# Feed-forward stages: each remainder tile's 256-column product directly behind its rounded tile's 512-column product

## What was changed

In `multiply_wide`, which only the feed-forward stages call, the two loops over a block's tiles become one. The wait for `s_wlo` moves from between the two rows of products to the block's start. Nothing else is changed; the number of products and their operands stay.

```diff
             hi, lo = tile_of(whi, s, k), tile_of(wlo, s, k)
             pe.wait_ge(s_whi, b + 1)
+            pe.wait_ge(s_wlo, b + 1)
             for j in part or range(k):
                 t = k0 + j
                 if need:
                     need(t)
                 pe.matmul(acc, hi[:, j, :], x[:, t, :, :], start=start and j == 0, stop=False)
-            pe.wait_ge(s_wlo, b + 1)
-            for j in part or range(k):
-                mm = pe.matmul(acc[:, T:2 * T], lo[:, j, :], x[:, k0 + j, 0, :], start=False,
+                mm = pe.matmul(acc[:, T:2 * T], lo[:, j, :], x[:, t, 0, :], start=False,
                                stop=stop and j == k - 1)
             if j == k - 1:
                 mm.then_inc(s_blk, 1)
```

## The computation

```python
D_MODEL = 1024; SEQ = 256; D_FF = 2816; FFN_RES_SCALE = 0.5

def swiglu(x, w_gate, w_up, w_down):
    return (jax.nn.silu(x @ w_gate) * (x @ w_up)) @ w_down

# in each of 2 layers, twice (before and behind the mixer):
h = h + FFN_RES_SCALE * swiglu(rms_norm(h, norm), gate, up, down)
```

## Where the time went without the edit

| | before |
|---|---|
| median of 3 runs | 1065.91 us |
| profiled execution, its own time | 1065.55 us |
| its span in the profile | 1063.7 us |
| granted TensorE clock, mean | 0.995 |
| PE (matmul) busy | 1050.4 us, 99% |
| PEld (weight load) busy | 944.8 us, 89% |
| DVE busy | 792.3 us, 74% |
| ACT busy | 611.4 us, 57% |
| line 217 (512 columns) in the chain that ended last | 45% |
| line 220 (256 columns) in the chain that ended last | 24% |

### One profiled run, no edit

The page is one execution under the profiler, slowest core; times in us unless marked ns, Lnnn a source line. Parts: engine busy times, 40 slices in busy tenths (PEclk is TensorE's granted clock), DMA queues, the critical chain, the costliest instruction groups (busy, mean ns, idle before and its releaser), DMA issues.

```text
span 1063.7 us, 18486 instructions
## 1 busy us (share of the span) xinstructions
PE 1050.4 (99%) x6678; PEld 944.8 (89%) x6678; DVE 792.3 (74%) x1137; ACT 611.4 (57%) x980; POOL 51.1 (5%) x70
## 2 busy tenths in 40 slices
PE   9999999999999999999999999999999999999997
PEld 8888888899998998888888888888999998888886
DVE  6788776679868878887666888776699578888653
ACT  6555554468976665555445665543456756656541
POOL 0200011100000000000111000011100000000011
PEclk9999999999998999999999999999999999999999
DMA  8866775549644656667755666685566446667671
GB/s 250 213 195 193 211 205 162 156 124 259 175 114 125 200 156 191 189 194 206 208 158 159 196 196 189 197 218 165 146 169 165 120 127 200 190 195 204 188 200 40
DMA packets 369283, 190.14 MB, mean 179 GB/s; under 512 B 5920, under 2 KB 368704, under 8 KB 369232
## 3 DMA queue, kind: packets, MB, share of 16 engines
q1 hardware_dynamic: 368976, 188.89, 63.0%
q0 software_dynamic: 256, 0.59, 0.3%
HBM read 187.86 MB, written 1.07 MB: 178 GB/s over the span
## 4 chain that ended last, share of the span: by engine, by line
PE 94%; ACT 3%; DVE 2%; issue 1%; DVEq 0%; ACTq 0%
PE psum L217 45%; PE psum L220 24%; PE psum L201 7%; PE psum L205 7%; PE psum L202 6%; PE psum L1898 1%; ACT whi L185 1%; PE psum L1523 1%; DVE wlo L190 1%; PE psum L966 0%; DVE arena L1195 0%; PE psum L956 0%; PE psum L883 0%; PE psum L939 0%; PE psum L957 0%
## 5 line engine op out<-in xcount | busy, mean ns | idle before, releaser
L190 DVE TENSOR_TENSOR wlo<-raw,whi 128x1024 fp32r<-128x1024 f32 (+1 forms) x324 | 416.9, 1305 | 76.1 <-ACT whi L185 74.7
L185 ACT ACTIVATE whi<-raw 128x1024 fp32r<-128x1024 f32 (+1 forms) x324 | 354.0, 1113 | 35.0 <-PE psum L205 26.3
L217 PE MATMUL psum<-xn,whi 128*128 128x512 f32 x1408 | 354.3, 393 | 0.5 <-DVE xn L307 0.5
L217 PEld LDWEIGHTS psum<-xn,whi 128*128 128x128 f32 x1408 | 253.4, 189 | 46.7 <-issue 0.6
L220 PEld LDWEIGHTS psum<-xn,wlo 128*128 128x128 f32 x1408 | 192.4, 190 | 13.8
L220 PE MATMUL psum<-xn,wlo 128*128 128x256 f32 x1408 | 196.9, 282 | 0.0
L217 PE MATMUL psum<-hid,whi 128*128 128x512 f32 x704 | 171.8, 391 | 0.0
L217 PEld LDWEIGHTS psum<-hid,whi 128*128 128x128 f32 x704 | 128.1, 189 | 24.0
L201 PE MATMUL psum<-xn,whi 128*128 128x256 f32 x480 | 122.1, 292 | 0.9 <-ACT whi L185 0.9
L202 PE MATMUL psum<-xn,whi 128*128 128x256 f32 x480 | 118.9, 285 | 0.0
L510 ACT ACTIVATE arena<-arena 128x256 f32<-128x256 f32 x88 | 36.8, 419 | 112.4 <-DVE arena L574 112.4
(11 more groups left out here) (230 smaller groups left out, 873.1 us busy)
## 6 DMA issues: line engine op xcount, KB each, us to landing
raw<-in_ffn_gate SPq DMA_DIRECT2D x88, 512.0 KB, 3.9
raw<-in_ffn_up SPq DMA_DIRECT2D x88, 512.0 KB, 3.9
raw<-in_ffn_down SPq DMA_DIRECT2D x64, 704.0 KB, 4.6
raw<-in_hyb_w_in SPq DMA_DIRECT2D x36, 512.0 KB, 4.9
raw<-in_dif_w_qkv SPq DMA_DIRECT2D x24, 512.0 KB, 4.5
raw<-in_hyb_w_out SPq DMA_DIRECT2D x16, 512.0 KB, 4.7
raw<-in_dif_w_o SPq DMA_DIRECT2D x8, 512.0 KB, 4.1
hid<-cs_rows SPq DMA_DIRECT2D x4, 512.0 KB, 6.9
```

What stands on the lines that cost most here:

```text
L185: act.activation(whi[:, s, 0:k * P], raw[:, s, 0:k * P], ACT.Copy).then_inc(s_whi, 1)
L190: dve.tensor_tensor(wlo[:, s, 0:k * P], raw[:, s, 0:k * P], whi[:, s, 0:k * P].bitcast(F32), ALU.subtract).then_inc(s_wlo, 1)
L217: pe.matmul(acc, hi[:, j, :], x[:, t, :, :], start=start and j == 0, stop=False)
```

## A guess before measuring

TensorE, busy for 99% of the span, was taken to bound the kernel, so its added waits lengthen the run: 1.2 + 4.8 + 0.7 + 0.9 = 7.6 us, giving 1073.5 us, range 1069.5 to 1077.

## Timing with the edit

The edit cost 0.93% of the run time.

| | before | after |
|---|---|---|
| median | 1066.60 us (4 runs, 1065.07 to 1067.41) | 1076.29 us (4 runs, 1074.70 to 1078.21) |
| ratio to before | 1 | 1.0093, 95% interval 1.0077 to 1.0108 |
| profiled execution, its own time | 1065.55 us | 1078.21 us |
| its span | 1063.7 us | 1076.4 us |
| granted TensorE clock, mean | 0.995 | 0.994 |

The change makes the kernel slower by 0.9%. A second series of the changed kernel gave 1073.54 us beside 1067.13 us: a ratio of 1.0058, interval 1.0035 to 1.0080. The execution that was profiled first is the slowest of its four, 1.9 us over their median, so its trace shows rather more loss than the medians do.

What follows compares the result with a forecast made beforehand.

Steps and rivals of the forecast that it cites:

- heads of the parts: Where the wide row used to hide the remainder's making, TensorE now waits; the four terms sum to 7.6 us.
- Start of the first stage: First block of the first stage: TensorE waits for all of `wlo`, which takes 1.23 us; +1.2 us.
- First down block of four stages: Where the down product begins: remainder ends near 135.3, TensorE starts at about 134.15; +1.2 us each, +4.8 us.
- Second block of the third stage: Block starts near 570.6; its `wlo`, first of three in 4.04 us, ends near 571.35; +0.7 us.
- Second block of the fourth stage: Last stage's second block: the same wait as in the third stage, by the timeline about +0.9 us.
- The second stage: Behind the hybrid mixer: its remainders are ready, so no wait was counted.
- The loops: Steady loops: no effect expected; a block takes 2.79 us from start to start, 349 ns a pair.
- some 5 us ahead of their blocks: Steady loops: remainder copies are finished this early, so the earlier wait is free there.
- 0.35 us for one pair: A part of a single tile, already in the new order: 570.68 - 570.33 = 0.35 us, the same as 349 ns.
- its rival: In all pairs: alternation saves 4 ns over 2112 pairs, 8.4 us, giving about 1065 us; within 0.2% had chance 0.06.

## Review

### Why the prediction was right, and what it did not see

The change puts each tile's 256-column remainder product directly behind its 512-column product, and for that TensorE must wait for a block's remainder tiles at the block's start.

**The main cause: the head waits.** The forecast said that the loss would come from the heads of the parts, where the row of wide products used to hide the making of the remainder. That is what happened: TensorE stopped seven times for a block's remainder tiles, and nearly all of the loss is these stops. With the wait moved alone and the two rows kept, the kernel took 1.0070 times the time of before (1.0042 to 1.0098), +7.5 us; the change itself measured 1.0093 (1.0077 to 1.0108) and, in a second series, 1.0058 (1.0035 to 1.0080). With the alternation nearly alone (the first two block pairs of each down part and the first pair of each stage left in two rows, one wait of 0.5 us left), the ratio was 1.0005 (0.9990 to 1.0019).

**The forecast's sum of the waits was 7.6 us; the trace of the kernel with the wait alone shows 9.2 us.** By terms:

- Start of the first stage: forecast 1.2, measured 1.31 us.
- First down block of four stages: forecast 1.2 each, measured 1.37. The arrival of the remainder was read rightly (it is finished 1.12 us behind the old start of the block); left out was the time from there to the first product, 0.25 us. Some 0.08 us more at each of these blocks, which no term had, goes with a slower start of the stream: in the changed kernel the first pair of products behind a stop takes 0.42 us and not 0.35.
- Second block of the third stage: forecast 0.7, measured 1.26 us. Here the step was wrong: one row showed three remainder copies in 4.04 us, and the forecast took a third of it, 1.35 us, for the first. It takes 1.77 us and the others 1.21. With the true length the first remainder is finished 1.11 us behind the old start of the block, and the first product comes 0.15 us later. The first copy runs beside GpSimd's sums, the others don't. The Trainium skill, "SBUF — State Buffer", section "SBUF: two separate sides", says that a VectorE operation with two SBUF inputs and a GpSimd operation that reads SBUF exclude one another from a shared port pair. The trace agrees: 1762 ns beside the sum, 1212 ns without. So do all seven traces of this case: 42 remainder copies began while this sum ran, and each ended 1.08 to 1.09 us behind the sum's end, whether 0.2 or 0.7 us of the sum were left, as if it had waited for it. The merged row of a timeline hides such a difference; the single durations were to be had.
- Second block of the fourth stage: forecast 0.9, measured 0.84 us.
- The second stage has no wait for a remainder at its start, as said.

**The loops: right in that no wait appears there, wrong in that the order is free of any effect.** The reason given for the first was too strong: the remainders were said to be finished some 5 us ahead of their blocks. In the trace of before they are finished 1.0 to 4.5 us ahead in the gate and up loops and 1.2 to 5.4 us in the down loops, which is still enough. For the second, the forecast read 0.35 us for one pair at a place where the new order already ran, and called it the same as 349 ns. In truth there are two rates, 346.7 and 353.3 ns a pair; a row in steps of 0.01 us can't tell them apart. Over one stage (528 pairs) the first saves about 1.2 us and the second costs about 2.3 us. The forecast named this doubt as its rival, with 4 ns a pair and 8.4 us, and allowed for it in either direction. Both directions are real, 2.5 ns a pair on the quick side and 4.1 ns on the slow one; what it did not think of is that both occur in one kernel and change from stage to stage and from execution to execution. In the profiled execution of the changed kernel two stages were quick and two slow, +2.1 us together against the kernel with the wait alone; in a second profiled execution three of four were slow and it took 1081.25 us. Over the 12 runs with the alternation nearly alone this about cancels (+0.5 us, between -1 and +2).

**The time.** 1073.5 us was forecast, 1076.29 measured in the first series and 1073.54 in the second. The nearness of the last is partly luck: the waits in the trace were 1.6 us larger than forecast, and the rates of the loops, left out of the sum, move one execution by some microseconds either way.

**What stays open.** What makes the two rates isn't known. The clock doesn't: the granted clock is 1.00 (2.4 GHz) in a quick and in a slow stretch of one trace, with the same DMA traffic (196 and 197 GB/s). A stage's code doesn't, since the same stage had either. A long stop doesn't, since with the head blocks in two rows the down parts went slow in all four stages with no stop, and in a kernel with a stop added ahead of each pair of gate and up blocks 16 of 44 stretches behind a stop of over 0.15 us were quick. The runs show only that the rate holds as long as the stream runs on, and that it may change at a wait or where blocks in two rows come between.

### What to carry to other kernels

A wait that costs nothing in the steady loop has to be priced at each head, where the producer is queued behind the end of the part before; here four heads of one kind were 5.5 of 9.2 us. Taking one such wait away can bring out the next, which it had hidden: with the first down block's wait gone, 0.7 us appeared at the third, whose remainder is finished 0.67 us behind the start of its block in the trace of before. And before one row of a few records is taken for "the same", ask for the period over many blocks: 1% of a pair, below the row's resolution, was worth some microseconds here.

### What the runs showed of the hardware

- A stream of weight loads and products of 512 and 256 columns in turn ran at one of two rates, 1040 or 1060 ns for three pairs. The rate held for 40 blocks and more, and was seen to change only at a wait or where other products came between. Eight wide and then eight narrow products always took 2793.3 ns a block, in every stage of two traces. With the same weights and columns, order alone moved the mean of a gate and up pair from 349.2 to 346.7 or 353.3 ns.
- By the Trainium skill, "TensorE: Matmul & The Clock Gate", section "Back-to-back issue gap", the gap of an isolated product is 518 cycles with 512 columns and 262 with 256 at the full clock, which gives an estimate of 325 ns for the pair. The traces here are 7% to 9% above it, at either rate.
- The first pair of products behind a stop takes 0.42 us in place of 0.35 us. In seven stops that is 0.5 us, which the end of a wait doesn't show.
- Long stops cost more than themselves, for the clock fell about them; short ones left it alone. With a stop added ahead of each pair of gate and up blocks, the granted clock fell to half (1.2 GHz) about each of eight stops of 3.8 to 6.8 us, and its mean to 0.967 where it had been 0.993 to 0.995. Over 115 us with 16 stops of 0.15 to 0.8 us between two such places it stayed at 1.00 (2.4 GHz).
- A VectorE subtraction of two 128x1024 tiles that began while GpSimd added two tiles ended 1.08 to 1.09 us behind the end of that sum in all 42 cases of seven traces, so 1.76 or 1.29 us in place of 1.21. Beside a GpSimd memset it took 1.22 us.
